# The state-space scan of a hybrid decoder: all eight pairs on VectorE, states in step order in two buffers, padded input products among the projections

**Profiler page.** One profiled execution on the slowest core, in us unless ns is written; L12 is line 12 of the kernel. 1 busy time (PEld: TensorE's weight loads), 2 busy tenths in 40 slices (PEclk: granted clock), 3 DMA queues, 4 the chain that ended last, 5 costly groups with the idle time before them and its releaser, 6 DMA issues. The chain is left out here.

```text
span 3757.2 us, 62333 instructions
## 1 busy us (share of the span) xinstructions
PE 3313.9 (88%) x21882; PEld 2936.5 (78%) x21882; DVE 1820.4 (48%) x2671; ACT 1206.8 (32%) x1445; POOL 793.9 (21%) x1515
## 2 busy tenths in 40 slices
PE   6799699767899999999977995997678999999998
PEld 4566477546799999999955664775477999999998
DVE  4666555542433333444456665556433333334444
ACT  2011255232333333333320112552323333333333
POOL 1666523222100000000026664222221000000000
PEclk8788799878999999999977887998789999999999
DMA  4224535565344444444331244355653444444443
GB/s 156 77 98 167 190 108 186 169 210 194 134 151 162 158 172 161 156 164 171 113 121 68 93 191 163 126 177 172 217 193 117 157 170 165 156 172 163 157 159 134
DMA packets 142918, 579.44 MB, mean 154 GB/s; under 512 B 20817, under 2 KB 92658, under 8 KB 116530
## 3 DMA queue, kind: packets, MB, share of 16 engines
q1 hardware_dynamic: 106706, 491.88, 36.1%
q0 software_dynamic: 23968, 71.07, 5.8%
q10 hardware_dynamic: 12096, 14.69, 1.2%
HBM read 570.02 MB, written 24.18 MB: 158 GB/s over the span
## 5 line engine op out<-in xcount | busy, mean ns | idle before, releaser
L988 PE MATMUL banks<-normed_hi,weights_hi 128*128 128x288 f32 x4736 | 1408.1, 297 | 55.3 <-POOL normed_lo L534 34.1
L988 PE MATMUL banks<-normed_lo,weights_hi 128*128 128x288 f32 x4736 | 1399.8, 296 | 0.0
L988 PE MATMUL banks<-normed_hi,weights_lo 128*128 128x288 f32 x4736 | 1395.0, 295 | 0.0
L1327 DVE TENSOR_TENSOR weights_lo<-weight_slots,weights_hi 128x2048 fp32r<-128x2048 f32 x296 | 680.7, 2300 | 1103.5 <-ACTq L1252 1103.5
L988 PEld LDWEIGHTS banks<-normed_hi,weights_hi 128*128 128x128 f32 x4736 | 890.3, 188 | 57.9 <-issue 55.0
L1249 ACT ACTIVATE weights_hi<-weight_slots 128x2048 fp32r<-128x2048 f32 x296 | 567.0, 1916 | 1142.6 <-PE banks L988 1134.8
L988 PEld LDWEIGHTS banks<-normed_hi,weights_lo 128*128 128x128 f32 x4736 | 894.7, 189 | 0.0
L988 PEld LDWEIGHTS banks<-normed_lo,weights_hi 128*128 128x128 f32 x4736 | 892.1, 188 | 0.6
L344 DVE TENSOR_TENSOR arena<-arena 128x192 f32<-128x192 f32 (+5 forms) x800 | 425.4, 553 | 44.8
L344 POOL TENSOR_TENSOR arena<-arena 128x64 f32<-128x64 f32 (+5 forms) x800 | 408.0, 520 | 86.2 <-issue 0.7
L605 PE MATMUL banks<-normed,weight_slots 128*128 128x288 f32 x1664 | 421.9, 417 | 0.0
(11 more groups left out here) (271 smaller groups left out, 2683.0 us busy)
## 6 DMA issues: line engine op xcount, KB each, us to landing
weight_slots<-in_w_gu SPq DMA_DIRECT2D x88, 2048.0 KB, 7.6
weight_slots<-in_w_down SPq DMA_DIRECT2D x44, 2048.0 KB, 7.7
weight_slots<-in_w_in SPq DMA_DIRECT2D x28, 2048.0 KB, 7.7
arena<-in_cache_cmp SPq DMA_DIRECT2D x256, 128.0 KB, 3.3
arena<-in_cache_cmp POOLq DMA_DIRECT2D x256, 128.0 KB, 3.4
weight_slots<-in_w_out SPq DMA_DIRECT2D x16, 2048.0 KB, 7.9
arena<-in_cache_slc_k SPq DMA_DIRECT2D x128, 128.0 KB, 2.4
arena<-in_cache_slc_k POOLq DMA_DIRECT2D x128, 128.0 KB, 2.9
```

What stands on the lines that cost most here:

```text
L988: mm = pe.matmul(out, wt[:, hf, col], x[:, rhs + c, :], start=begin and c == 0 and i == 0, stop=hf == 1 and c == k - 1 and i == 2, skip_gr ...
L1327: return dve.tensor_tensor(out, a, b, op)
```

**Old kernel.**

| what | value |
|---|---|
| median of 3 runs | 3755.5 us (3750.58 to 3756.93) |
| the profiled execution: time, span | 3758.73 us, 3757.2 us |
| TensorE, VectorE, ScalarE, GpSimd busy | 88%, 48%, 32%, 21% of the span |
| first scan to the end of the last `y_evac`, layer 1 | 74.89 to 418.97 us |
| the same, layer 2 | 1945.83 to 2289.88 us |

**Task.**

```python
u, q, kc, vc, ks, vs, kw, vw, g = jnp.split(xn @ p['w_in'], IN_SPLITS, axis=-1)
...
lam_bar = jnp.exp(lam * dt)
b_bar = ((lam_bar - 1.0) / lam)[..., None] * b
bu = lax.complex(jnp.einsum('btgp,gnp->btgn', uf, b_bar.real),
                 jnp.einsum('btgp,gnp->btgn', uf, b_bar.imag))
a = jnp.broadcast_to(lam_bar, bu.shape)
a_cum, h = lax.associative_scan(_linear_combine, (a, bu), axis=1)
h = h + a_cum * lax.complex(h0[..., 0].astype(jnp.float32), h0[..., 1].astype(jnp.float32))[:, None]
y = (jnp.einsum('gpn,btgn->btgp', p['ssm_c_re'].astype(jnp.float32), h.real)
     - jnp.einsum('gpn,btgn->btgp', p['ssm_c_im'].astype(jnp.float32), h.imag))
y = (y + p['ssm_d'].astype(jnp.float32) * uf).reshape(bsz, t_len, SSM_WIDTH)
z = jax.nn.gelu(y)
```

**Patch.**

- The scan of all eight pairs runs on VectorE. GpSimd no longer scans; it loads `ssm_b` and `ssm_c` a quarter at a time, zeroes a tile and keeps the last states.
- There are two state buffers, `HSB[q % 2]`, and in each the tokens lie step by step: the 16 chunks' token 0, then their token 1, and so on; the samples likewise. A step of the scan reads and writes 16 neighbouring floats per pair and part. ScalarE brings `u` into that order when it copies it for the products (`b_slot`), and `y_evac` brings the output back.
- The coefficients are prepared once for all quarters and levels (`AIQ`, `LEVELS`); `coef` is gone. The correction is done for four pairs at a time, because its two scratch tiles are now 960 wide and lie over tables that are loaded again later.
- The input products take all 128 rows: `BZ` holds each pair's 32 rows of `b_bar` with zeros in the other 96, and ScalarE fills it with eight small copies a quarter. They stand among the products of a projection slot: one after each product for the first quarter, one after every second product for the others.
- TensorE's order is new: `y_out(q - 1)`, a plain slot, `turn_b(q + 1)`, a slot with the next quarter's input products, a plain slot. `y_evac(q - 1)` stands in the middle of `scan(q)`, and `bbar(q + 2)` after its steps.

```diff
-    s_hs, s_bn, s_cb, s_bbn, s_bbs, s_cbs, s_t1, s_t2, s_pwr, s_pwi, s_h0, s_hl, s_ca, s_c1, s_c2, s_lam = carve(
-        [QP * 2 * TOK, 2048, 2048, 512, 512, 512, 1920, 1920, 512, 512, 512, 576, 256, 256, 256, 26 * 32])
-    HS = s_hs.rearrange("p (j r t) -> p j r t", j=QP, r=2)
...
+    s_hs, s_bn, s_cb, s_bbn, s_bz, s_cbs, s_h0, s_hl, s_ca, s_c1, s_c2, s_aiq, s_lam = carve(
+        [2 * QP * 2 * TOK, 1024, 1024, 512, 2048, 512, 512, 576, 256, 256, 256, 320, 26 * 32])
+    s_t1, s_t2 = (CT[:, at[2] + 960 * i:at[2] + 960 * i + 960] for i in range(2))
+    HSB = [s_hs[:, 4608 * i:4608 * i + 4608].rearrange("p (j r t) -> p j r t", j=QP, r=2) for i in range(2)]
...
-    BBS = s_bbs.rearrange("p (r t x) -> p r t x", r=2, t=2)
+    BZ = s_bz.rearrange("p (j r x) -> p j r x", j=QP, r=2)
...
+            def scan(eng, q, half_way, stepped):
+                sl = slice(q * QP, q * QP + QP)
+                hs, ca = HSB[q % 2], CA
...
+                def advance(level, prev, cur, n):
+                    arq, aiq = LEVELS[level][0][:, sl], AIQ[:, level, sl, :]
+                    t1, t2 = (v[:, 0:16 * n].rearrange("p (j r c) -> p j r c", j=QP, r=2) for v in (s_c1, s_c2))
+                    tt(t1, prev, arq.unsqueeze(2).unsqueeze(3).to_broadcast([P, QP, 2, n]), ALU.mult)
+                    tt(t2, swapped(prev), aiq.unsqueeze(3).to_broadcast([P, QP, 2, n]), ALU.mult)
...
+                advance(0, H0[:, sl, :, :], hs[:, :, :, SEQ:SEQ + NB], NB)
+                for i in range(1, NT):
+                    advance(0, hs[:, :, :, SEQ + NB * (i - 1):SEQ + NB * i], hs[:, :, :, SEQ + NB * i:SEQ + NB * i + NB], NB)
+                for i in range(1, CH):
+                    advance(0, hs[:, :, :, CH * (i - 1):CH * i], hs[:, :, :, CH * i:CH * i + CH], CH)
+                    if i == CH // 2:
+                        half_way()
+                stepped()
+                eng.tensor_copy(ca, hs[:, :, :, SEQ - CH:SEQ])
                 eng.drain()
...
+                    advance(1 + i, ca[:, :, :, 0:CH - d], ca[:, :, :, d:CH], CH - d)
...
+                    for h4 in range(2):
+                        js, jq = slice(4 * h4, 4 * h4 + 4), slice(q * QP + 4 * h4, q * QP + 4 * h4 + 4)
+                        t1, t2 = (v.rearrange("p (j i c) -> p j i c", j=4, c=CH - 1) for v in (s_t1, s_t2))
+                        pr, pi = (v[:, jq, :].unsqueeze(3).to_broadcast([P, 4, CH, CH - 1]) for v in (PWR, PWI))
+                        own = ca[:, js, r, 0:CH - 1].unsqueeze(2).to_broadcast([P, 4, CH, CH - 1])
+                        other = ca[:, js, 1 - r, 0:CH - 1].unsqueeze(2).to_broadcast([P, 4, CH, CH - 1])
+                        tt(t1, pr, own, ALU.mult)
+                        tt(t2, pi, other, ALU.mult)
+                        eng.drain()
+                        tt(t1, t1, t2, ALU.add if r else ALU.subtract)
+                        eng.drain()
+                        h = hs[:, js, r, 0:SEQ].rearrange("p j (i c) -> p j i c", c=CH)[:, :, :, 1:CH]
+                        tt(h, h, t1, ALU.add)
+                        eng.drain()
...
+                pool.memset(s_bz, 0.0).then_inc(S["zero_set"], 1)
+                for q in range(2):
+                    load_b(q)
+                    load_c(q)
...
-                with pool.Fori(0, 4) as q:
-                    pool.wait_ge(S["bu_evac"], 16 * q + 18)
-                    scan(pool, q, QP - POOL_PAIRS, QP)
-                    pool.drain().then_inc(S["pool_scanned"], 1)
+                for q in range(4):
+                    if q < 2:
+                        pool.wait_ge(S["bbar_ready"], q + 1)
+                        pool.wait_ge(S["c_slot"], q + 1)
+                        load_b(q + 2)
+                        load_c(q + 2)
                     pool.wait_ge(S["scan_done"], q + 1)
...
+                def bu(q, k):
+                    if k == 0:
+                        pe.wait_ge(S["bbar_evac"], q + 1)
+                    j, r = divmod(k, 2)
+                    pe.wait_ge(S["bu_evac"], q * 16 + k + 1)
+                    pe.matmul(bank(6 + k % 2)[:, 0:TOK], BZ[:, j, r, :], NV[:, j // 4, :], start=True, stop=True)\
+                        .then_inc(S["bu_done"], 1)
+                def project(n, q=None, every=2):
+                    s = n % 2
+                    pe.wait_ge(S["proj_evac"], n + 1)
+                    pe.wait_ge(full[s], 16 * (n // 2) + 16)
+                    for m in range(2):
+                        for c in range(KC):
+                            mm = pe.matmul(PS[s][:, m, 0:TOK], WR[:, s, c, 128 * m:128 * m + 128], hc(c),
+                                           start=c == 0, stop=c == KC - 1)
+                            if m == 1 and c == KC - 1:
+                                mm.then_inc(used[s], 1)
+                            k = KC * m + c
+                            if q is not None and k % every == every - 1 and k // every < 16:
+                                bu(q, k // every)
...
+                def turn_b(q):
+                    pe.wait_ge(S["bbar_ready"], q + 1)
+                    if q:
+                        pe.wait_ge(S["y_evac"], q)
...
+                def y_out(q):
+                    pe.wait_ge(S["scan_done"], q + 1)
+                    pe.wait_ge(S["c_slot"], q + 1)
+                    pe.wait_ge(S["bbar_evac"], min(q + 2, 4))
+                    pe.wait_ge(S["y_evac"], q + 1)
...
-                turn_b(1)
-                bu(0, 1)
-                project(1, 0)
-                with pe.Fori(0, 3) as q:
-                    pe.wait_ge(S["y_evac"], q + 1)
-                    turn_b(q + 2)
-                    for s in range(2):
-                        project(s, 2 * q + 1)
-                    y_out(q + 1, q + 2)
-                    bu(q + 1, q + 2)
-                    for s in range(2):
-                        project(s, 2 * q + 2)
+                turn_b(0)
+                project(1, 0, 1)
+                for q in range(4):
+                    if q:
+                        y_out(q - 1)
+                    project(3 * q + 2)
+                    if q < 3:
+                        turn_b(q + 1)
+                        project(3 * q + 3, q + 1)
+                    else:
+                        project(3 * q + 3)
+                    if 3 * q + 4 < 14:
+                        project(3 * q + 4)
...
+                    act.activation(NV[:, :, 0:SEQ].rearrange("p m (i c) -> p m i c", c=CH),
+                                   PJ[:, 2 * q:2 * q + 2, 0:SEQ].rearrange("p m (c i) -> p m i c", i=CH), ACT.Copy)
+                    act.activation(NV[:, :, SEQ:TOK].rearrange("p m (t b) -> p m t b", b=NB),
+                                   PJ[:, 2 * q:2 * q + 2, SEQ:TOK].rearrange("p m (b t) -> p m t b", t=NT), ACT.Copy)
+                    for g in range(4):
+                        o = 32 * g
+                        for r in range(2):
+                            act.activation(BZ[o:o + 32, g:QP:4, r, :],
+                                           bank(4)[o:o + 32, 256 * r:256 * r + 256].rearrange("p (t x) -> p t x", t=2), ACT.Copy)
...
-                        evac(HS[:, k // 2, k % 2, :], bank(6 + k % 2)[:, 0:TOK], "bu_evac")
+                        evac(HSB[q % 2][:, k // 2, k % 2, :], bank(6 + k % 2)[:, 0:TOK], "bu_evac")
...
-                project_out(1, 0)
-                with act.Fori(0, 3) as q:
-                    b_slot(q + 1)
-                    for s in range(2):
-                        project_out(s, 2 * q + 1)
-                    act.wait_ge(S["y_done"], q + 1)
-                    c_slot(q + 1)
-                    act.wait_ge(S["state_kept"], 2 * q + 2)
-                    states(q + 1)
-                    for s in range(2):
-                        project_out(s, 2 * q + 2)
+                project_out(1)
+                for q in range(4):
+                    if q:
+                        act.wait_ge(S["y_done"], q)
+                        c_slot(q)
+                    project_out(3 * q + 2)
+                    if q < 3:
+                        b_slot(q + 1)
+                        act.wait_ge(S["state_kept"], 2 * q)
+                        states(q + 1)
+                    project_out(3 * q + 3)
+                    if 3 * q + 4 < 14:
+                        project_out(3 * q + 4)
...
+                        for a, b_, pat, mov in ((0, SEQ, "p (c i) -> p c i", "p (i c) -> p c i"),
+                                                (SEQ, TOK, "p (b t) -> p b t", "p (t b) -> p b t")):
+                            n = dict(i=CH) if a == 0 else dict(t=NT)
+                            zo, pj = (v[:, 2 * q + t, a:b_].rearrange(pat, **n) for v in (ZB, PJ))
+                            dve.scalar_tensor_tensor(out=zo, in0=pj, scalar=PR[:, C_D + 2 * q + t:C_D + 2 * q + t + 1],
+                                                     in1=PS[2][:, t, a:b_].rearrange(mov, **n), op0=ALU.mult, op1=ALU.add)
...
-                dve.wait_ge(tables_in, 16)
```

(12 more changed lines are left out.)

139 lines of the change are left out of this document (43 added, 96 removed).

**Estimate beforehand.** TensorE bounds the whole run (88% busy), but the changed stage is one chain of scan, outputs, products, scan. Saving 85 us a layer, 170, plus 2 lost, turns 3758.73 into 3591, median 3587; range 3566 to 3640.

**Effect.** New time over old: 0.9583, so faster.

The changed kernel takes **3600.18 us** (median of 4 runs, 3593.85 to 3606.71) against 3756.22 (4 runs): a ratio of 0.9583, 95% interval 0.957 to 0.9596. It is 156 us faster, in the range of the forecast and 13 us over its point, 3587.

The account below looks back on a forecast made before the run.

Parts of the forecast that it names:

- The step and the scan: VectorE's scan of eight pairs: prompt step 1.84 us, correction 4.85, a quarter 58.9 us against some 70 before.
- the dear bound: VectorE's 256-element scan operations keep today's cost an element, about 0.61 us each instead of 0.42; 3675 us, chance 0.09.
- the 137 ns: Excess of VectorE's strided 192-element steps, 497 ns against 360 for neighbours; from stride or GpSimd, gone either way.
- The first scan: Start of VectorE's first scan in layer 1, claimed at 79.6 us, 4.7 us later than before.
- TensorE's chain: TensorE's slots, input products, outputs, waits and gate product from 61.4 sum to 327.8 us, 2 us behind VectorE's 325.7.
- The reading of PSUM: VectorE's `y_evac`, split in four and reading PSUM every 64 bytes, takes 1.7 us, between 1.3 and 2.5.
- The clock as a rival: Input products among TensorE's slots keep the clock at 0.50 through four slots, costing 94 us a layer; 3774, chance 0.05.
- The forecast's sign for this rival: TensorE's granted clock between 85 and 130 us not being 1.00 would show half clock in slots with products.
- What lies behind: After the stage, the window copy ends near 335 us, just when GLU weights are wanted; loses 0 to 6 us a layer, taken 1.
- The forecast's sign for its fourth rival: TensorE standing still between `y_evac` and the first GLU product would show colliding loads behind the stage.
- its fourth rival: Behind the stage, GLU weights, window copy and cache pages collide, losing 10 us a layer; 3607 us, chance 0.08.
- The sum: Whole kernel: profiled 3758.73 less 170 for both layers plus 2 lost behind gives 3591; median 3587 us.

Follow-up runs that it names:

- the run with the products later: Changed kernel with input products of quarters 1 to 3 starting behind the eighth product of their slot instead of the second: 3586.91 us.

**Why the forecast was right and where it was not.**

- **The step and the scan: right.** 1.83 us against 1.84, a correction 4.76 against 4.85. The choice between 0.42 and 0.61 us an operation decided 88 us; it was made by shape, and the shape was the reason: the run with strided steps and no GpSimd took 594 ns, next to the dear bound. The forecast had left open whether stride or GpSimd cost the 137 ns; it was mostly the stride. For the correction it took passes of 1.66 us, while all 32 passes of layer 1 took 1.87 on the mean, beside a scanning GpSimd; without it the lower number was the right one.
- **The first scan: right**, 79.39 against 79.6, and the scans follow each other with no wait.
- **TensorE's chain: right in sum, in part by luck, off in four terms.** Its end with the gate product came at 329.05 (forecast 327.8), then `y_out` and `y_evac` to 332.4 (forecast 333.9). The waits for `b_slot` were 3.00 and not 2.5 us each, and the clock fell behind each of them, which the forecast's 1.00 from 66 to 325 had excluded; the outputs cost 2.18 instead of 4.1 each, since the clock was up when they came, and `y_evac` 1.19 instead of 1.7. The falls cost some 6.4 us (an estimate from TensorE's starts at 106.52 to 111.23, 168.56 to 172.06 and 230.36 to 236.83, against 0.488 us a product), and the three cheaper outputs gave some 6 back: two misses of the sum that happened to cancel.
- **The reading of PSUM: no surcharge.** The forecast weighed a sentence of the Trainium skill, "PSUM — Partial Sum Buffer", section Specifications, against the strided reading: any non-contiguous access slows matmuls significantly. The sentence is on matmuls; taken for VectorE, it would have made `y_evac` longer. Four operations took 1.19 us, below the forecast's lower bound of 1.3, and 0.25 more than the two of before. One operation of 256 elements at 64 bytes took 477 ns on the mean, one of 288 neighbours in the kernel before 510; the 32 elements between them come to 1.03 ns each, what a neighbour costs in the forecast's rows (1.04).
- **The clock as a rival: right to reject it, for the reason given.** Products of all rows kept 1.00; the same products on 32 rows, in the same places, did not in two slots of four of the profiled layer 1. Only the short falls behind pauses were left. The forecast's sign for this rival, a clock other than 1.00 between 85 and 130, did show, from 106.7 to 110.1: a sign without a length could not tell such a fall from a slot at half clock.
- **What lies behind: the step that failed.** The forecast set the copy's end near 335 and the demand at 336, bounded the loss at 0 to 6 us a layer and took 1. It measured 14.7 in both layers, 7.4 a layer. The 47 us that it read as the copy's end held the first GLU load of the kernel before as well, landed at 368.1. So the sum took the landing of the weights for the end of the copy, and it was still short: the copy was issued at 290.2 instead of 288, copy and load took 49.3 instead of 47, and the weights were wanted at 334.6, 1.4 earlier. They landed at 339.5, a wait of 4.89. The wait itself lowered the clock, a term that the sum did not have, so that the first GLU product took 10.98 instead of 8.03 us. The forecast's sign for its fourth rival, TensorE standing still before the first GLU product, showed. That rival, 3607 at 10 us a layer, had the mechanism and nearly the size, and the measured time is nearer to it than to 3587; it deserved far more than 0.08.
- **The sum.** With 14.7 in place of 2 it gives 3600 for the median instead of 3587. That this is the measured number is luck: the stage gave 2.9 more than the 170 reckoned, and the median lay 0.3 and not 3.2 under the profiled execution, and these two cancel.

**What to carry over.**

A stage that becomes shorter pulls forward whatever was queued in its shadow: look in the DMA queue for the long transfer that ended in time only because the stage was long, and count from its issue to the landing of the load behind it, and add the clock after the wait. Between two prices of an operation take the row with the same shape of access, and lay the data out so that the repeated small operation runs over neighbours. A cheaper operation in a chain of two engines brings its time only if the order also lets them work side by side: here a third of the gain came without the overlap, and with a poor order none.

**What the runs showed of the hardware.**

- An add or multiply of 256 floats on VectorE took 423 ns with the states in runs of 16 neighbours and 594 with them sixteen floats apart; beside a scanning GpSimd 192 neighbours took 405 on the mean where 356 were reckoned.
- Passes of 720 elements on VectorE and 240 on GpSimd took 1.20 to 1.24 and 1.13 to 1.18 us when they ran at the same time, 0.91 and 0.64 to 0.69 when they did not.
- VectorE read PSUM at a distance of 64 bytes at no price that shows: 477 ns for 256 elements, 510 for 288 neighbours.
- The pauses of TensorE of 3.00 us in the changed kernel were followed by a granted clock of 0.50 for 3 to 7 us (from 106.7, 168.1 and 229.6 in layer 1), and the wait for the GLU weights by the same. It was not always so: a pause of 3.13 us that ended at 162.05, in the run with the products later, left the clock at 1.00.
- A load of 1 MB behind a copy of 8.1 MB on SyncE's queue landed 48.5 us after the copy's issue in the kernel before and 49.3 in the changed one; with the copy in pieces ahead of it, it took 4.7 us from issue to landing.
- Matmuls on 32 rows, one after each or every second full product, went with a clock of 0.50 for the whole of the first slot in both layers and most of the second in one, and with 1.00 in the others; with padded rows it came to 1.00 by 66 us in the first slot and stayed there but for the falls behind pauses.
